# A hybrid encoder trunk on one core: each engine's own order of steps in the mixers' projection stage, and state-space angles computed in the second feed-forward half

### What does this kernel compute?

```python
for i in range(DEPTH):                                   # DEPTH = 2
    h = h + 0.5 * swiglu(rms_norm(h, norm_ff1[i]), w1_ff1[i], w3_ff1[i], w2_ff1[i])
    z = rms_norm(h, norm_mix[i]) @ w_in[i]
    fq, fk, fv, ff, su, rq, rk, rv, rg, aq, ak, av = split_columns(z)
    mix = concatenate([fox_attention(...), s5_mixer(su, ...), retention(...), swa_sink_attention(...)])
    h = h + mix @ w_out[i]
    h = h + 0.5 * swiglu(rms_norm(h, norm_ff2[i]), ...)
    h = h + (p[i] @ w_ple_proj[i]) * sigmoid(rms_norm(h, norm_ple[i]) @ w_ple_gate[i])

def s5_mixer(u, ...):            # 16 groups of 16 channels, each with a 64-wide complex state
    lam_bar = exp(lam * dt);  b_bar = ((lam_bar - 1) / lam)[..., None] * b
    bu = einsum('gpc,bsgc->bsgp', b_bar, ug)
    states = scan over s of  state = lam_bar * state + bu
    y = einsum('gcp,bsgp->bsgc', c, states).real
    y = gelu(y + d_skip * u);  return y * sigmoid(y @ w_glu + b_glu)
```

### What was edited?

The mixers' list is rewritten. A unit is now two steps, ("z", name) for PE and ("evac", name) for DVE and ACT; a tile is s5in on PE, trig on ACT, rot and scan on DVE, s5out on PE; vturn, scale and swap are filled by PE in one place and drained (vcopy, scaled, roped) in a later one. `plan_banks` gives the units banks 0 and 1 in turn, and the small steps 2 and 3, from step `rows_inv` on 2, 3 and 7. Both s5 output halves use bank 6, the first emptied early by ("yd", 0). The angles and factors, `s5_angles` and the new `s5_factors`, move to the start of the second feed-forward half and are kept in one tile, `ang_made`, which a DMA on ACT's queue copies to `ang` at the start of the mixers, in front of the other loads. `ph_cos` goes: the quarter turn is added to `ph_chunk` instead. The loads are waited for in two groups (`mix_in`, `mix_late`), and POOL does the phases of tiles 0 and 1 ahead of the splits of units 4 and 5.

```diff
@@ mixer_order
-    steps = [("z", "su0"), ("norm",), ("z", "su1"), ("s5angles",), ("z", "fq0"), ("flogit",), ("s5c",), ("s5in", 0),
-             ("s5scan", 0)]
+    steps = [("z", "su0"), ("norm",), ("evac", "su0"), ("z", "su1"), ("s5in", 0), ("trig", 0),
+             ("evac", "su1"), ("wfgain",), ("flogit",), ("s5c",), ("flog",), ("fln",)]
     for n, name in enumerate(rest):
...
+        s, odd = n // 2, n % 2
+        steps.append(("z", name))
+        if odd and 0 < s < NS5 or s == NS5 and not odd:
+            steps.append(("s5out", s - 1))
+        if not odd and 0 < s < NS5:
+            steps += [("s5in", s), ("trig", s)]
+        steps += [("zsq", x) for x in to_sum]
...
         if turned_next:
             steps.append(("vturn", turned_next))
+        ahead = behind
+        behind = waiting[:2] if n > ROWS_AT else []
+        del waiting[:len(behind)]
+        steps += behind
+        if s < NS5:
+            steps.append((("rot", "scan")[odd], s))
...
+        steps += [(BEHIND[kind], x) for kind, x in ahead]
+        steps.append(("evac", name))
...
-        s = (n - 1) // 2
-        if n % 2 and 0 < s < NS5:
-            steps.append(("s5scan", s))
-        if n % 2 == 0 and 0 < n <= 2 * NS5:
-            if s + 1 < NS5:
-                steps.append(("s5in", s + 1))
-            steps.append(("s5out", s))
...
+ROWS_AT = 9
+BEHIND = {"scale": "scaled", "swap": "roped"}
@@ plan_banks
+    extras, extra = (2, 3), 0
         if kind == "z":
-            b.rotate(st, free, closes=False)
+            b.claim(st, Z_ORDER.index(st[1]) % 2, closes=False)
         elif kind in ("vturn", "flogit", "scale", "swap"):
-            b.rotate(st, free)
+            b.claim(st, extras[extra % len(extras)])
+            extra += 1
+        elif kind == "rows_inv":
+            extras, extra = (2, 3, 7), 0
@@ gpsimd
+                phases(L, 0)
+                phases(L, 1)
                 for s in range(NS5):
                     for j in (4 + 2 * s, 5 + 2 * s):
                         split_unit(L, BASE["in"], 0, U_IN, j, 8)
-                    phases(L, s)
+                    if s >= 2:
+                        phases(L, s)
@@ scalar
+            def s5_exps(L):
+                tiny = tiny_made
+                nc.scalar.activation(tiny[:, DT, :], par[:, PAR["ldt"]], ACT.Exp).then_inc(*s5_act.inc())
+                act.wait_ge(*s5_par.at(L, 1))
+                nc.scalar.activation(tiny[:, RR, :], tiny[:, RED, :], ACT.Exp)
+            def s5_turn(L):
...
+                act.wait_ge(*s5_par.at(L, 2))
+                nc.scalar.activation(tiny[:, SIN, :], tiny_i[:, 0, :], ACT.Sin, scale=TURN)
...
@@ mixers, scalar
+                act.dma_start(ang[:], ang_made[:, 0:ANGLES]).then_inc(*mix_in.inc())
...
@@ main loop, scalar
                 feed_forward(L, 0)
+                s5_exps(L)
                 for k in range(KD):
                     for u in range(3):
                         high(L, BASE["ffb0"] + 3 * k + u + SLOTS)
+                    if k == 0:
+                        s5_turn(L)
                     prepare(L, 1, k, par[:, PAR["g_mix"]])
@@ main loop, vector
                 feed_forward(L, 0)
+                s5_angles(L)
+                s5_factors(L)
                 add_and_prepare(L, 0, "ffb0", par[:, PAR["g_mix"]], 3, 0.5)
```

More of the change, by code:

```diff
@@ L77 @@
 NS5 = 8
+ANGLES = T + (15 + 2 * 8) * NS5
 EARLY_UNITS, EARLY_Y = 2, 7
@@ L134, in mixer_order @@
 def mixer_order():
-    steps = [("z", "su0"), ("norm",), ("z", "su1"), ("s5angles",), ("z", "fq0"), ("flogit",), ("s5c",), ("s5in", 0),
-             ("s5scan", 0)]
-    later = []
+    rest = Z_ORDER[2:]
+    steps = [("z", "su0"), ("norm",), ("evac", "su0"), ("z", "su1"), ("s5in", 0), ("trig", 0),
+             ("evac", "su1"), ("wfgain",), ("flogit",), ("s5c",), ("flog",), ("fln",)]
     turned_next = None
-    rest = Z_ORDER[2:]
+    to_square, to_sum = [], []
+    waiting, behind = [], []
     for n, name in enumerate(rest):
[L144 to L152, removed]
+        s, odd = n // 2, n % 2
[5 more added lines that the diff above has]
+        steps += [("zsq", x) for x in to_sum]
+        if to_sum and to_sum[-1] == "ak0":
+            steps.append(("rows",))
+            waiting += [("scale", x) for x in NORMED] + [("swap", x) for x in ROPED[:3]]
+        to_sum = []
         if turned_next:
             steps.append(("vturn", turned_next))
+        ahead = behind
[4 more added lines that the diff above has]
+            steps.append((("rot", "scan")[odd], s))
+        if n == 1:
+            steps.append(("fsum",))
+        if n == ROWS_AT:
+            steps.append(("rows_inv",))
+        if n == ROWS_AT + 1:
+            steps.append(("yd", 0))
+        steps += [(BEHIND[kind], x) for kind, x in ahead]
+        steps.append(("evac", name))
+        if turned_next:
+            steps.append(("vcopy", turned_next))
             turned_next = None
-        steps += now
+        steps += [("square", x) for x in to_square]
+        to_sum, to_square = to_square, []
         if name in V_ORDER:
@@ L159, in mixer_order @@
         if name in NORMED:
-            later.append(("zsq", name))
-        if name == "ak0":
-            later += [("rows",), ("rows_inv",)] + [("scale", x) for x in NORMED] + [("swap", x) for x in ROPED[:3]]
+            to_square.append(name)
         if name in ROPED[3:]:
-            later.append(("swap", name))
-        s = (n - 1) // 2
-        if n % 2 and 0 < s < NS5:
-            steps.append(("s5scan", s))
-        if n % 2 == 0 and 0 < n <= 2 * NS5:
-            if s + 1 < NS5:
-                steps.append(("s5in", s + 1))
-            steps.append(("s5out", s))
+            waiting.append(("swap", name))
     steps.append(("late",))
-    steps += [("square", st[1]) for st in later if st[0] == "zsq"] + later
-    steps += [("scores", 0), ("exp", 0), ("yd",)]
+    steps += [(BEHIND[kind], x) for kind, x in behind]
+    for kind, x in waiting:
+        steps += [(kind, x), (BEHIND[kind], x)]
+    steps += [("scores", 0), ("exp", 0), ("yd", 1), ("gelu",)]
     last = len(JOBS) - 1
@@ L238, in __init__ @@
     def __init__(self):
-        self.last, self.closed, self.bank, self.before, self.number, self.turn = [None] * 8, [0] * 8, {}, {}, {}, 0
+        self.last, self.closed, self.bank, self.before, self.number = [None] * 8, [0] * 8, {}, {}, {}
     def claim(self, key, bank, closes=True):
@@ L1035, in mixers @@
                         act.wait_ge(*zsq_used.at(L, 7))
-                        nc.scalar.activation(r14, psum[3][0:14, :], ACT.Sqrt, bias=EPS, scale=1.0 / HD)\
+                        nc.scalar.activation(r14, psum[7][0:14, :], ACT.Sqrt, bias=EPS, scale=1.0 / HD)\
                             .then_inc(*rroot_ready.inc())
-                    elif kind == "vturn":
+                    elif kind == "vcopy":
                         v = V_ORDER.index(st[1])
-                        ps = full(L, st)
+                        ps = full(L, ("vturn", st[1]))
                         nc.scalar.activation(v_tok[:, :, P * V_COL[st[1]]:P * V_COL[st[1]] + P],
@@ L1420, in mixers @@
                         V.reciprocal(r14, r14).then_inc(*r14_ready.inc())
-                    elif kind == "scale":
-                        ps = full(L, st)
+                    elif kind == "scaled":
+                        ps = full(L, ("scale", st[1]))
                         zt = z[st[1]]
```

135 lines of the change are left out of this document (65 added, 70 removed).

### What did one profiled run look like?

The page is one execution under the profiler, slowest core; times in us unless marked ns, Lnnn a source line. Parts: engine busy times, 40 slices in busy tenths (PEclk is TensorE's granted clock), DMA queues, the critical chain, the costliest instruction groups (busy, mean ns, idle before and its releaser), DMA issues.

```text
span 2392.5 us, 26535 instructions
## 1 busy us (share of the span) xinstructions
PE 2273.6 (95%) x9180; PEld 1692.2 (71%) x9180; DVE 962.3 (40%) x1296; ACT 769.3 (32%) x1080; POOL 891.0 (37%) x388
## 2 busy tenths in 40 slices
PE   7999999878899999999989999997798999999999
PEld 5888887444457888888868888874454578888887
DVE  5222224868355422222362222248673553222124
ACT  4333223211253333322343332232113443333222
POOL 3444444433102444444344444444331034444442
PEclk9999999888789999999999999998897899999999
DMA  4222333111101222233222223331111022222332
GB/s 137 97 96 96 95 91 122 47 35 44 51 1 53 97 96 96 94 97 99 80 80 98 95 97 96 96 117 45 44 36 50 1 72 95 96 96 93 97 95 84
DMA packets 56087, 192.13 MB, mean 80 GB/s; under 512 B 6216, under 2 KB 6344, under 8 KB 55760
## 3 DMA queue, kind: packets, MB, share of 16 engines
q1 hardware_dynamic: 51840, 180.38, 23.4%
q10 hardware_dynamic: 4176, 10.84, 1.4%
HBM read 189.09 MB, written 2.10 MB: 80 GB/s over the span
## 4 chain that ended last, share of the span: by engine, by line
PE 42%; issue 37%; POOL 15%; DVE 4%; ACT 1%; POOLq 1%; DMA 0%; DVEq 0%; ACTq 0%; SPq 0%
PE psum L658 36%; POOL w_lo L591 14%; PE psum L814 2%; PE psum L717 1%; DVE s5b L1342 1%; PE psum L715 1%; POOL s5sin L611 1%; POOL s5cos L611 1%; DVE s5cos L1344 1%; DVE s5a L1340 0%; PE psum L728 0%; PE psum L905 0%; POOLq L590 0%; DVE s5sin L1345 0%; PE psum L744 0%
## 5 line engine op out<-in xcount | busy, mean ns | idle before, releaser
L591 POOL TENSOR_TENSOR w_lo<-w_raw,w_hi 128x1024 fp32r<-128x1024 f32 (+2 forms) x352 | 831.6, 2364 | 1469.2 <-ACT w_hi L954 1469.1
L658 PE MATMUL psum<-xh,w_hi 128*128 128x512 f32 x1856 | 734.6, 396 | 25.0 <-DVE xl L1178 25.0
L658 PE MATMUL psum<-xl,w_hi 128*128 128x512 f32 x1856 | 725.5, 391 | 0.0
L658 PE MATMUL psum<-xh,w_lo 128*128 128x512 f32 x1856 | 725.4, 391 | 0.0
L954 ACT ACTIVATE w_hi<-w_raw 128x1024 fp32r<-128x1024 f32 (+2 forms) x352 | 359.9, 1022 | 729.1 <-PE psum L658 706.2
L658 PEld LDWEIGHTS psum<-xh,w_hi 128*128 128x128 f32 x1856 | 350.0, 189 | 126.8 <-DVE xl L1178 28.9
L658 PEld LDWEIGHTS psum<-xl,w_hi 128*128 128x128 f32 x1856 | 350.3, 189 | 74.7 <-issue 2.9
L658 PEld LDWEIGHTS psum<-xh,w_lo 128*128 128x128 f32 x1856 | 350.1, 189 | 73.6
L658 PE MATMUL psum<-gh,w_lo 128*128 128x512 f32 x704 | 278.1, 395 | 0.0
L658 PE MATMUL psum<-gh,w_hi 128*128 128x512 f32 x704 | 278.1, 395 | 0.0
L658 PE MATMUL psum<-gl,w_hi 128*128 128x512 f32 x704 | 278.1, 395 | 0.0
(11 more groups left out here) (218 smaller groups left out, 1842.5 us busy)
## 6 DMA issues: line engine op xcount, KB each, us to landing
w_raw<-in_w SPq DMA_DIRECT2D x208, 512.0 KB, 3.3
w_raw<-in_w SPq DMA_DIRECT2D x64, 448.0 KB, 3.3
w_raw<-in_w_in SPq DMA_DIRECT2D x40, 512.0 KB, 3.3
w_raw<-in_w_out SPq DMA_DIRECT2D x16, 512.0 KB, 3.3
w_raw<-in_w_gate SPq DMA_DIRECT2D x16, 512.0 KB, 3.2
h<-in_x_t ACTq DMA_DIRECT2D x8, 256.0 KB, 8.0
dec<-in_decay ACTq DMA_DIRECT2D x2, 1024.0 KB, 5.2
w_raw<-in_w_proj SPq DMA_DIRECT2D x8, 256.0 KB, 2.6
```

Source lines behind the costliest of these rows:

```text
L591: nc.gpsimd.tensor_tensor(lo[:, 0:tiles, :], raw[:, 0:tiles, :], hi[:, 0:tiles, :].bitcast(F32), ALU.subtract).then_inc(*w_ready.inc(times))
L658: mm = nc.tensor.matmul(out_ap, w[:, t, :], x[:, k0 + t, :], start=(first and t == picks[0] and n == 0), stop=(last and t == picks[-1] and ...
```

### How fast was the old version?

| what | value |
|---|---|
| median of three timed runs | 2395.86 us (2390.26 to 2398.57) |
| span of the profiled execution, first to last instruction | 2392.5 us; the page gives no other time of it |
| busy over the span | PE 2273.6 us (95%), DVE 962.3 (40%), ACT 769.3 (32%), POOL 891.0 (37%) |
| mean granted clock of TensorE | 0.954 |

### What was expected?

PE was taken as nearest to the bound, losing time to DVE waits and lower clock. The stage, 188.1 + 14 + 1.5 + 2.5 = 206.1 us, saves 34.0 and 31.1 from 2392.5; plus 3.4 gives 2331 us, range 2294 to 2367.

### What happened to the run time?

Run time went down by 2.8%.

| kernel | median, us | runs | lowest to highest |
|---|---|---|---|
| before | 2393.06 | 4 | 2386.78 to 2398.57 |
| changed | 2324.79 | 4 | 2322.70 to 2328.48 |

The ratio is 0.972, with a 95% interval of 0.970 to 0.974: 68 us less. The forecast was 2331 us. A second set of runs gave 2329.05 us (2322.0 to 2331.61) and 0.9733 (0.9703 to 0.9762).

The account below looks back on a forecast made before the run.

Parts of the forecast that it names:

- the waits for the scan: PE's seven s5out steps waiting for the scan's last DVE operation, 19.6 us per layer before; claimed to go.
- The stage without waits: Mixers' stage, first projection unit to first score matmul, PE's steps added up before the later waits: 188.1 us.
- Two bank waits: In periods 6 and 7 a scale and a swap on PE wait for DVE drains: 4.2 us, 7.0 each with extras.
- The clock behind each wait: PE's work behind each bank wait runs at the lower clock, costing 2.2 us more per wait.
- contention with POOL: Two of a tile's six DVE operations may meet a split on POOL: some 0.6 us per bank wait.
- DVE late elsewhere: Allowance for DVE arriving late at other tight places, such as first row sum and first scale steps: 2.5 us.
- the start: Lower clock behind PE's 0.7 us wait at s5in 0, early in the stage: 1.5 us, between 0 and 2.2.
- The cover of the angles: Second feed-forward half: moved angles finish before PE wants unit 7 at 298.5, at 290.5 or 295 with collisions; cost 0.
- PE never waits for banks: Rival for the mixers' stage: DVE drains in time or the waits hide, giving 2298 us; chance 0.20.
- DVE becomes the bound: Rival for the mixers' stage: every period from 3 to 7 loses a wait with its clock, 2363 us; chance 0.19.
- The cover fails: Rival at unit 7 of the second feed-forward half: it comes late by about 8 us per layer, 2347; chance 0.07.
- The slower rival: Dense small fp32 steps keep PE at 1.2 GHz in the mixers' stage, costing 76 us more: 2447; chance 0.04.

Follow-up runs that it names:

- drain_again: The drain_first kernel unchanged, timed and profiled a second time: 2299.24 us, ratio 0.9618 to the kernel before.
- drain_first: Changed kernel, but in periods with a tile DVE drains the earlier scale and swap products before the tile: 2301.28 us, ratio 0.9617.
- late_update4: Changed kernel plus four unused DVE reciprocals (3.35 us each) between the factors and the addition to h: 2337.45 us, ratio 0.9767.
- wide_scale: drain_first plus scale products over 128 rows instead of 14, the further rows zero: 2290.71 us, ratio 0.9574.
- wide_only: Changed kernel with scale products over 128 rows instead of 14, drains left where they were: 2316.18 us, ratio 0.9682.
- late_and_angles: Kernel before with s5out one projection unit later and angles and factors moved to the second feed-forward half; old order and banks otherwise: 2305.29 us, ratio 0.9633.
- late_angles_wide: late_and_angles plus scale products over 128 rows instead of 14: 2302.59 us, ratio 0.9634.

### Why was the prediction right?

The forecast was 2331 us and the medians 2325 and 2329. The mechanism came as forecast: the waits for the scan gone, two waits for a bank in their place, the angles covered. Inside the stage, errors had opposite signs, and that they nearly cancel (206.1 against 204.4) is luck.

- **The stage without waits, 188.1 us.** drain_again, with the same products, has 187.8 with these waits of PE in it:

```profile
PE psum L854 <- DVE v_tmp L1531: 1.2, 1, 1.2
PE psum L863 <- ACT sq L1068: 0.4, 1, 0.4
...
```

   With two of 0.2 us they are 2.0 us, and the lower clock behind the first costs 1.6 more (9.1 over 7.6), so the stage without any of this is 184.2: adding it up from rows came out 3.9 us too long, some 2%. The largest part is two row sums that cost no time: in periods 2 and 3 a row sum runs beside the products of an s5out that writes other output columns. The period is 17.75 us there and 18.6 in period 1, where they share their columns; I had 18.74 for all three:

```profile
450.42 0.59 PE L835 MATMUL psum<-s5sin,s5c 128*32 128x512 f32 x1
450.43 0.59 PE L860 MATMUL psum<-sq,rows_t 128*14 128x512 f32 x1
```

- **Two bank waits.** They are where the prediction put them, 4.33 us each against 4.2, and drain_first removed them by the order alone, which shows their cause.
- **The clock behind each wait, 2.2 us: the term that was mis-sized.** I took it from one s5out behind 3.12 us. From the start of the step pair to the next s5out PE needs 7.6 us at full clock (7.3 where the pair are swaps) and 11.6 behind the first wait; behind the swap's it is 10.4, from these rows of the changed kernel:

```profile
555.59 2.08 PE L876 MATMUL psum<-z_aq,sqr 128*128 128x512 f32 x2 [4.33 <-DVE z_ak L1458]
...
565.96 1.04 PE L835 MATMUL psum<-s5t,s5c 128*32 128x512 f32 x2
```

   That is 4.0 and 3.1 us. In layer 1 it is 4.2 and 1.6, a mean of 3.2 over the four. In the earlier trace rows the work behind the wait had been an s5out alone; here it is a pair of products and then part of a unit that stay at the lower level. The 0.6 us for contention with POOL did not occur: the six operations of tile 6 took 0.68 to 0.75 each.
- **DVE late elsewhere, 2.5 us, and the start, 1.5.** The start cost nothing: s5in 0 follows the second unit at 395.80 without a wait. Elsewhere one wait of 1.2 us for a vturn came, and behind it the scale pair of period 5 at the lower level:

```profile
496.52 0.81 PE L851 MATMUL psum<-sqr,v_tmp 128*128 128x128 f32 x4 [1.19 <-DVE v_tmp L1528]
497.25 3.78 PE L867 MATMUL psum<-ssq,rows_t 14*128 14x512 f32 x4
...
507.91 1.04 PE L835 MATMUL psum<-s5t,s5c 128*32 128x512 f32 x2
```

   10.7 us from the pair to s5out, 3.1 over 7.6. This I had excluded, since a wait of 0.83 us had cost no clock. The rule that I drew from that one row, that a short wait is harmless, failed for all narrow pairs of period 5 (1.6 to 4.3 us over the full clock) and for two of the four wide ones (1.7).
- **The sum.** 184.2 + 4.3 + 4.3 + 1.2 in waits + 4.0 + 3.1 + 3.1 in clock = 204.2, and the stage has 204.4. The forecast's 206.1 was near it because the errors offset each other: 3.9 too much in the base, 4.0 at the start and elsewhere and 1.2 of contention, against 3.0 too little in and behind the two long waits and 4.3 in period 5 (1.2 + 3.1).
- **The cover of the angles.** Predicted end of unit 7's split 290.5 for a unit wanted at 298.5; measured about 288.3 and 297.1. No wait appeared, and late_update4 found the end of the spare time at 9.5 us. That the worst case fits was a slip: 298.1 doubles the terms without rows on top of 290.5, and on top of the 295 with all collisions it is 302.5, past 298.5. It did not come to that. Collisions with splits came as counted in kind. The integer additions of the tables met two, and the conversion to integers one (2.08 us instead of 0.17):

```profile
272.28 0.17 DVE L1296 CUSTOM_DVE_ANT_0 ang_made<-ang_made 128x16 uint16<-128x16 uint16 x1 [0.18 <-DVE ang_made L1296]
272.63 1.93 DVE L1296 CUSTOM_DVE_ANT_0 ang_made<-ang_made 128x16 uint16<-128x16 uint16 x1 [0.18 <-DVE ang_made L1296]
...
277.63 2.22 DVE L1296 CUSTOM_DVE_ANT_0 ang_made<-ang_made 128x32 uint16<-128x32 uint16 x1 [0.18 <-DVE ang_made L1296]
```

   An addition of 0.17 us becomes 1.93 when a split starts on POOL just before it (2.12 us from 272.41), and ends with it. The Trainium skill (SBUF — State Buffer, "Who interferes with whom") says that whoever issues first has the ports that the two engines share for the whole instruction, and that the other blocks; the trace agrees. It cost nothing, as DVE had nothing else to do there.

**The rivals.** "PE never waits for banks" (2298) is what drain_first built, and it gave 2299 to 2301. "DVE becomes the bound" fell: DVE was idle for 12 us before the tile. "The cover fails" fell, with 9.5 us to spare. The slower rival, that dense small steps keep PE at the lower level, fell: with the long waits gone the stage has a clock of 0.96 to 0.99 (drain_first, drain_again), and in one of its four stages alone did small steps lose the clock without a wait in front (10.8 against 7.6 us). s5out itself runs at full clock, 592 to 605 ns for one half where it had 1002.

**Where the gain comes from.** By the single edits, moving s5out alone gives 0.9731 and moving the angles alone 0.9946, and both together 0.9633: about 63, 14 and 87 us of the medians. That is 10 us more than the sum of the two, since each uncovers waits that the other takes away. The rest of the change costs some 20 us of this again (0.972 and 0.9733 against 0.9633). drain_first gives it back with one edit to the place of the drains (0.9617), so that place accounts for the loss; the bank plan and the split of units were not run by themselves.

What stays open: why the clock fell in period 6 of drain_first in layer 0 and not in the three other stages of the same kernel. The steps and their widths are the same in all four, so something else decides it, and no run here varied it. The widths of s5in and of vturn were not varied either.

### What carries over to other kernels?

When an engine waits in front of a step, first try that one step a unit later before a new order for everything: here that alone gave as much as the whole change. Where a wait remains, look at what the releasing engine did before it; if it stood idle, as DVE did for 12 us, the cure is the place of the drain in its list and not less work. Price a wait on TensorE at its own length plus the work behind it that then runs at half the clock, here 1.6 to 4.2 us behind 4.3, and read that from a place with the same kind of work behind it. And before a slow row is put down to what the instructions are, look at the same place in the other layer and in a second trace of the same kernel.

### What the hardware did that I had not expected

- TensorE's clock fell to its lower level without a wait just in front, in a run of fp32 products with 32 and 14 rows: two scale steps took 3.27 us (drain_first, layer 0, period 6). In the three other traced stages of that kernel the same steps took 1.98.
- Behind a wait of 1.2 us, two scale steps of 14 rows and the unit after them lost 1.6 to 4.3 us to the clock; with 128 rows and zeros in the rest they lost nothing in layer 0 and 1.7 us in layer 1 (wide_scale and wide_only). The pair directly behind a wait of 4.3 us is as slow with 128 rows (3.69 us against 3.78), though the next s5out then starts 9.1 and 9.6 us behind the pair's start and not 10.7 to 11.8.
- Products on different rows of the array ran side by side: two scale steps on rows 0 to 13 and an s5in on rows 32 to 63 took 1.9 us together in late_and_angles, and 3.7 with the first widened to 128 rows (late_angles_wide). So did products with different output columns, a row sum beside an s5out.
- Integer additions of 16 and 32 columns on DVE take 0.17 us, and 1.93 and 2.22 when they meet a split on POOL.
